# Decay matrices of the state-space heads: both directions copied out of PSUM at once, selected and exponentiated in SBUF

## What was changed

`heads_seg` issues one matmul for each direction, over 40 rows that hold the cuts, the shifts and selectors, with no mask. ScalarE copies both directions to SBUF in one instruction of 128x1024 (`head_start`). VectorE writes the backward exponents over the forward ones where the mask `later` is set (`head_select`); ScalarE takes one exponential of 128x512 in place (`head_decays`), and VectorE multiplies by C.B (`head_weights`, now one instruction). The next head's `heads_seg` waits for the copy (`ec`) where it waited for the exponentials. The second direction's part on the diagonal and the skip term D*x go to GpSimd (`own_tokens`), which adds them to `ytm`; ScalarE's `yb` products and four VectorE additions for each group are gone. GpSimd also writes the cuts and shifts to DRAM once and loads the rows of each group (`head_rows`). Left out below are the memory map, the transposes and constants of the prologue, and the removed copies to `sel`.

```diff
-            def pair_decays(hh):
-
-                r = hh % 2
+            def head_start(hh):
                 act.wait_ge(s["sm"], HPG * q + hh + 1)
                 if hh >= 2:
                     act.wait_ge(s["yd"], HPG * q + hh - 1)
-                for d in (0, 1):
-                    for b in range(LBLK):
-                        ins = act.activation(block(m[f"e{d}{r}"][:, :], b), block(S[:, d, :], b), ACT.Exp,
-                                             bias=m["shiftT"][:, b, bass.ds(q * HPG + (d * NH + hh), 1)])
-                ins.then_inc(s["em"], 1)
+                act.activation(m[f"e{hh % 2}"][:, :, :], S[:, 0:2, :], ACT.Copy).then_inc(s["ec"], 1)
+
+            def head_decays(hh):
+                act.wait_ge(s["sl"], HPG * q + hh + 1)
+                e = m[f"e{hh % 2}"][:, 0, :]
+                act.activation(e, e, ACT.Exp).then_inc(s["em"], 1)
...
                         if q is not None and 3 <= j < 7:
-                            pair_decays(2 * (j - 3))
-                        if q is not None and ci == 1:
-                            act.wait_ge(s["skip"], q * GT + GT)
+                            head_start(2 * (j - 3))
                         if ci:
                             convolved(ci - 1)
+                        if q is not None and 3 <= j < 7:
+                            head_decays(2 * (j - 3))
                         if ci or q is not None:
...
-                if q is not None and j == 1:
-                    act.wait_ge(s["yout"], q * 32 + 16)
-                    for i_ in range(GT):
-                        act.activation(m["yb"][:, i_, :], m["xfm"][:, i_, 0:NLAT], ACT.Identity,
-                                       scale=m["dsk"][:, bass.ds(q * GT + i_, 1)]).then_inc(s["skip"], 1)
                 if q is not None and 3 <= j < 7:
                     if before is None:
-                        pair_decays(2 * (j - 3))
-                    pair_decays(2 * (j - 3) + 1)
+                        head_start(2 * (j - 3))
+                        head_decays(2 * (j - 3))
+                    head_start(2 * (j - 3) + 1)
+                    head_decays(2 * (j - 3) + 1)
...
+        def head_select(dve, q, hh):
+            dve.wait_ge(s["ec"], HPG * q + hh + 1)
+            dve.memset(m["carry"][:, :], 0.0)
+            e = m[f"e{hh % 2}"]
+            dve.copy_predicated(by_block(e[:, 0, :]), m["later"][:, :, :].to_broadcast([P, LBLK, P]), by_block(e[:, 1, :])).then_inc(s["sl"], 1)
+
         def head_weights(dve, q, hh):
-            r = hh % 2
             dve.wait_ge(s["em"], HPG * q + hh + 1)
-            e0, e1 = m[f"e0{r}"][:, :], m[f"e1{r}"][:, :]
-            dve.tensor_tensor(e0, e0, e1, ALU.add).then_inc(s["mm"], 1)
-            dve.wait_ge(s["mm"], 2 * (HPG * q + hh) + 1)
-            dve.tensor_tensor(e0, e0, m["cb"][:, :], ALU.mult).then_inc(s["mm"], 1)
+            e = m[f"e{hh % 2}"][:, 0, :]
+            dve.tensor_tensor(e, e, m["cb"][:, :], ALU.mult).then_inc(s["mm"], 1)
 
         def head_out(dve, q, hh):
+            if hh == 0:
+                dve.wait_ge(s["owna"], 2 * q + 2)
...
+                h0 = 2 * (j - 3)
                 if q is not None and 3 <= j < 7:
-                    head_weights(dve, q, 2 * (j - 3))
+                    head_select(dve, q, h0)
+                    head_weights(dve, q, h0)
                     if j > 3:
-                        head_out(dve, q, 2 * (j - 3) - 1)
+                        head_out(dve, q, h0 - 1)
                 for u in range(4):
                     if q is not None and j < 3:
                         chain_vector(dve, q, 4 * j + u)
+                    if q is not None and 3 <= j < 7 and u == 3:
+                        head_select(dve, q, h0 + 1)
                     tap(u + 1)
                 if q is None:
                     for _ in range(DT_DVE.count(j)):
                         next(dt)
                 if q is not None and 3 <= j < 7:
-                    head_weights(dve, q, 2 * (j - 3) + 1)
-                    head_out(dve, q, 2 * (j - 3))
+                    head_weights(dve, q, h0 + 1)
+                    head_out(dve, q, h0)
...
-                        dve.tensor_tensor(yb, yb, S[:, i_, :], ALU.add).then_inc(s["ya"], 1)
-                    for i_ in range(GT):
-                        yb = m["yb"][:, i_, :]
-                        dve.wait_ge(s["ya"], GT * q + i_ + 1)
-                        dve.tensor_tensor(yb, yb, m["z"][:, bass.ds(q % 2, 1), i_, :].rearrange("p a t -> p (a t)"),
+                        dve.tensor_tensor(yb, S[:, i_, :], m["z"][:, bass.ds(q % 2, 1), i_, :].rearrange("p a t -> p (a t)"),
                                           ALU.mult).then_inc(s["yz"], 1)
...
+        def head_rows(pool, g):
+
+            hs = slice(g * HPG, (g + 1) * HPG)
+            for e in (0, 1):
+                for d in (0, 1):
+                    r = (2 * e + d) * HPG
+                    pool.dma_start(m["hrow"][r:r + HPG, :], cut_park[e, d, hs, :]).then_inc(s["hin"], 16)
+                    pool.dma_start(m["hsel"][HK + e * LBLK:HK + (e + 1) * LBLK, d * HPG:(d + 1) * HPG, :],
+                                   shift_park[e, d, hs, :].rearrange("h (b t) -> b h t", t=P)).then_inc(s["hin"], 16)
+
+        def own_tokens(pool, q):
+
+
+            def step(n, ins):
+                ins.then_inc(s["owns"], 1)
+                pool.wait_ge(s["owns"], 11 * q + n)
+
+            def heads(ap):
+                return ap.rearrange("p (b a) -> p b a", a=1).to_broadcast([P, LBLK, HPG])
+
+            pool.wait_ge(s["stc"], 6 * q + 2)
+            step(1, pool.tensor_tensor(by_block(m["own"][:, 0:NLAT]), by_block(m["cb"][:, :]),
+                                       ident[:, :].rearrange("p (a t) -> p a t", a=1).to_broadcast([P, LBLK, P]), ALU.mult))
+            half = P // 2
+            for n in range(7):
+                own = by_block(m["own"][:, 0:NLAT])
+                to = m["owncb"][:, 0:LBLK].rearrange("p (b a) -> p b a", a=1) if half == 1 else own[:, :, 0:half]
+                step(2 + n, pool.tensor_tensor(to, own[:, :, 0:half], own[:, :, half:2 * half], ALU.add))
+                half //= 2
+            step(9, pool.tensor_tensor(m["ownx"][:, :, :], m["dtT"][:, :, q * HPG:(q + 1) * HPG], heads(m["owncb"][:, 0:LBLK]),
+                                       ALU.mult))
+            step(10, pool.tensor_tensor(m["ownx"][:, :, :], m["ownx"][:, :, :],
+                                       m["dall"][:, q * HPG:(q + 1) * HPG].rearrange("p (a h) -> p a h", a=1)
+                                       .to_broadcast([P, LBLK, HPG]), ALU.add))
+            pool.wait_ge(s["stc"], 6 * q + 6)
+            pool.wait_ge(s["yout"], q * 32 + 16)
+            step(11, pool.tensor_tensor(m["xown"][:, :, :].rearrange("p b (h c) -> p (b h) c", c=HP),
+                                       m["xtm"][:, 0:LBLK, :].rearrange("p b (h c) -> p (b h) c", c=HP),
+                                       m["ownx"][:, :, :].rearrange("p b (h a) -> p (b h) a", a=1)
+                                       .to_broadcast([P, LBLK * HPG, HP]), ALU.mult))
+            pool.wait_ge(s["ymc"], 12 * q + 12)
+            for bs in (slice(0, 2), slice(2, 4)):
+                pool.tensor_tensor(m["ytm"][:, bs, :], m["ytm"][:, bs, :], m["xown"][:, bs, :], ALU.add)\
+                    .then_inc(s["owna"], 1)
+
         def heads_seg(pe, q, hh):
 
             if hh == 0:
                 for d in (0, 1):
                     pe.wait_ge(states_of[d], state(q, NBLK - 1))
-                pe.wait_ge(s["cbs"], q + 1)
+                pe.wait_ge(s["hcon"], 2)
+                pe.wait_ge(s["hin"], 128 * q + 128)
             else:
-                pe.wait_ge(s["em"], HPG * q + hh)
+                pe.wait_ge(s["ec"], HPG * q + hh)
             for d in (0, 1):
-                pe.matmul(S[:, d, :], m["sel"][:, d * HPG + hh:d * HPG + hh + 1].to_broadcast([P, P]),
-                          m["cuts"][:, :], start=True, stop=False)
-                ins = pe.matmul(S[:, d, :], m["identb"][:, :], m[f"neg{d}"][:, :], start=False, stop=True)
+                ins = pe.matmul(S[:, d, :], m["hsel"][0:HR, d * HPG + hh, :], m["hrow"][0:HR, :], start=True, stop=True)
             ins.then_inc(s["sm"], 1)
 
         def heads_y(pe, q, hh):
...
+                if g == 0:
+                    pool.wait_ge(s["dtl"], 1)
+                    for to, n in ((cut_park, "cuts"), (shift_park, "shifts")):
+                        pool.dma_start(to.rearrange("e d h t -> (e d h) t"), m[n][:, :]).then_inc(s["cutp"], 16)
+                    pool.wait_ge(s["cutp"], 32)
+                    head_rows(pool, g)
+                own_tokens(pool, g)
+                if g < GROUPS - 1:
+                    pool.wait_ge(s["sm"], HPG * (g + 1))
+                    head_rows(pool, g + 1)
+                if g == GROUPS - 1:
```

More of the change, by code:

```diff
@@ L66 @@
 BC0, CC0 = XBC0 + DI, XBC0 + DI + GROUPS * P
+HK = 4 * HPG
+HR = HK + 2 * (NLAT // P)
 SSM_IN = CC0 + GROUPS * P + 2 * NH
```

(56 more changed lines are left out.)

## The program it belongs to

```python
    z, xbc, dt = jnp.split(h @ w_in, ...)
    xbc = jax.nn.silu(centred_depthwise_conv(xbc, conv_w, conv_b))
    ...
    yl_f, _ = ssd_chunk_scan(xl, dtl[:, :, 0], a[0], bl, cl, sc_f)
    yl_b, _ = ssd_chunk_scan(flip(xl), flip(dtl[:, :, 1]), a[1], flip(bl), flip(cl), sc_b)
    ...
    y = (y_f + y_b + d_skip[:, None] * xs).reshape(bsz, m, SSM_D_INNER) * jax.nn.silu(z)
    y = rmsnorm(y.reshape(bsz, m, SSM_GROUPS, SSM_D_INNER // SSM_GROUPS),
                norm_w.reshape(SSM_GROUPS, -1)).reshape(bsz, m, SSM_D_INNER)
    return y @ w_out
```

## The kernel as it stood

| | |
|---|---|
| median of 3 runs | 2108.13 us (2107.93 to 2113.0) |
| the profiled execution | 2112.67 us, span 2110.9 us |
| busy over the span | TensorE 2042.1, VectorE 1275.2, ScalarE 863.3, GpSimd 113.8 us |
| granted TensorE clock | 0.996 of full speed |
| ScalarE weight split, 128x1024, mean | 1014 ns |
| ScalarE table load | 1283 ns each |
| VectorE product of two 128x512 in `head_weights` | 692 ns |

### Its profile

The page is one execution under the profiler, slowest core; times in us unless marked ns, Lnnn a source line. Parts: engine busy times, 40 slices in busy tenths (PEclk is TensorE's granted clock), DMA queues, the critical chain, the costliest instruction groups (busy, mean ns, idle before and its releaser), DMA issues.

```text
span 2110.9 us, 33676 instructions
## 1 busy us (share of the span) xinstructions
PE 2042.1 (97%) x12785; PEld 1807.2 (86%) x12800; DVE 1275.2 (60%) x1958; ACT 863.3 (41%) x1392; POOL 113.8 (5%) x175
## 2 busy tenths in 40 slices
PE   7999999999999999999999999999998999999998
PEld 5899999998889999999999878787775788888887
DVE  7665655557475773764766867777777553333335
ACT  3544433435232341332433555657384335232232
POOL 1111010010010000000000100000000000000000
PEclk9999999999999999999999999999999999999999
DMA  8422223323432432433332221312216222333332
GB/s 305 144 84 75 76 83 90 90 62 120 120 88 78 138 117 80 137 98 91 101 91 70 82 61 41 96 36 66 72 50 239 60 80 87 97 94 100 98 91 90
DMA packets 297918, 204.71 MB, mean 97 GB/s; under 512 B 5396, under 2 KB 289421, under 8 KB 296013
## 3 DMA queue, kind: packets, MB, share of 16 engines
q1 hardware_dynamic: 294349, 180.04, 29.0%
q0 software_dynamic: 3456, 23.09, 3.0%
HBM read 189.47 MB, written 13.63 MB: 96 GB/s over the span
## 4 chain that ended last, share of the span: by engine, by line
PE 80%; DVE 9%; ACT 6%; issue 3%; DMA 1%; SPq 0%; ACTq 0%; DVEq 0%; POOL 0%; POOLq 0%
PE G L328 55%; PE G L1253 13%; ACT e L2010 1%; PE S L2148 1%; PE S L886 1%; DVE acc L2179 1%; PE S L2144 1%; PE S L857 1%; DVE hlo L767 1%; DVE wlo L315 1%; PE S L465 1%; DVE hn L758 1%; ACT whi L311 1%; DMA adalo<-in_ada_w_dram 1%; PE G L449 1%
## 5 line engine op out<-in xcount | busy, mean ns | idle before, releaser
L328 PE MATMUL G<-hhi,whi 128*128 128x384 f32 (+2 forms) x1760 | 569.4, 374 | 20.3 <-DVE hlo L767 10.0
L315 DVE TENSOR_TENSOR wlo<-raw,whi 128x1024 fp32r<-128x1024 f32 (+2 forms) x213 | 248.1, 1165 | 471.6 <-ACT whi L311 470.8
L328 PE MATMUL G<-hhi,wlo 128*128 128x384 f32 (+2 forms) x1760 | 527.1, 350 | 0.0
L328 PE MATMUL G<-hlo,whi 128*128 128x384 f32 (+2 forms) x1760 | 526.2, 349 | 0.0
L311 ACT ACTIVATE whi<-raw 128x1024 fp32r<-128x1024 f32 (+2 forms) x213 | 215.9, 1014 | 721.8 <-PE G L328 587.2
L328 PEld LDWEIGHTS G<-hhi,whi 128*128 128x128 f32 x1760 | 315.5, 188 | 85.3 <-issue 37.7
L328 PEld LDWEIGHTS G<-hhi,wlo 128*128 128x128 f32 x1760 | 322.8, 188 | 20.1
L328 PEld LDWEIGHTS G<-hlo,whi 128*128 128x128 f32 x1760 | 323.2, 188 | 17.5
L328 PE MATMUL G<-mhi,whi 128*128 128x384 f32 (+2 forms) x544 | 163.6, 349 | 2.0 <-issue 0.9
L328 PE MATMUL G<-mhi,wlo 128*128 128x384 f32 (+2 forms) x544 | 162.6, 347 | 0.0
L328 PE MATMUL G<-mlo,whi 128*128 128x384 f32 (+2 forms) x544 | 162.5, 347 | 0.0
(11 more groups left out here) (360 smaller groups left out, 3020.2 us busy)
## 6 DMA issues: line engine op xcount, KB each, us to landing
raw<-in_ffn_w_in_dram SPq DMA_DIRECT2D x52, 512.0 KB, 3.9
raw<-in_ssm_w_in_dram SPq DMA_DIRECT2D x41, 512.0 KB, 4.0
raw<-in_hg_w_in_dram SPq DMA_DIRECT2D x40, 512.0 KB, 4.2
adaw<-in_ada_w_dram SPq DMA_DIRECT2D x20, 1024.0 KB, 5.3
adaf<-in_ada_w_dram SPq DMA_DIRECT2D x20, 1024.0 KB, 5.2
sraw<-in_ffn_w_in_dram SPq DMA_DIRECT2D x36, 512.0 KB, 5.1
raw<-in_ffn_w_out_dram SPq DMA_DIRECT2D x32, 384.0 KB, 3.5
raw<-in_ssm_w_out_dram SPq DMA_DIRECT2D x16, 512.0 KB, 4.1
```

The lines of the kernel that those rows point to most:

```text
L315: dve.tensor_tensor(wlo[pn.slot][:, 0:kt, :], raw[pn.slot][:, 0:kt, :], f32(whi[pn.slot][:, 0:kt, :]), ALU.subtract).then_inc(s["lo"], 1)
L328: ins = pe.matmul(G[:, tl.slot, g0:g0 + n], w[pn.slot][:, k, :], r[:, k_base + k, t0:t0 + n], start=(first and k == 0 and i == 0), stop=(l ...
```

## Timing with the edit

New time over old: 1.0104, so slower.

The changed kernel takes 2130.78 us (median of 7 runs, 2126.09 to 2144.31) against 2109.73 us before (7 runs, 2107.93 to 2113.75): a ratio of 1.0104, 95% interval 1.0082 to 1.0126. It is slower by 21 us in these medians, by 22 us in the ratio, where 10 us were forecast and 2127 us was the top of the range.

What follows compares the result with a forecast made beforehand. The prediction took TensorE to bound the kernel, with ScalarE near its limit in the first three groups. It summed 2108 + 16 (first three groups) - 4 (last group) to about 2119 us and predicted 2118 us, range 2100 to 2127.

Steps and rivals of the forecast that it cites:

- 2108 + 16 - 4: Whole kernel: 2108 us before, 16 us lost in the first three groups, 4 us regained in the last; about 2119 us.
- way to the other side: Whole kernel: cheap selection, lag absorbed by buffers, matmuls saved, half the waits gone; about 2093 us; chance of faster 0.25.
- the 14 us of matmuls: TensorE, head exponents: two matmuls instead of four save 0.44 us a head, 14 us over 32 heads.
- The main cause: Inside each head ScalarE waits for VectorE; the odd head's selection stands behind three taps, its exponential behind the selection.
- The loop: ScalarE and VectorE, each panel of the first three groups: 13.4 us, against TensorE's 11.2 (wide) or 8.4 (narrow).
- The selection, scaled from another predicated copy: VectorE, between a panel's even and odd exponentials: about 0.75 us, scaled from the 580 ns of 128x384.
- The saving on TensorE: One head's exponents hold TensorE 0.88 us; two matmuls instead of four make it 0.44 us, 14 us over 32 heads.
- the forecast's own measure: TensorE's time held by one head's exponents before the change: 0.88 us, from 1407.07 to 1407.95.
- GpSimd's addition may delay the first head a little: First head: GpSimd's addition may delay it a little; no size given.
- the 4 us that the forecast gained in the last group: Last group, no taps: copy, selection and exponential take about 2.9 us a head instead of 3.45, giving back 4 us.
- The forecast's 16 us for the first three groups: First three groups: TensorE waits for head weights in panels 4 to 7, about 5 us longer each, 16 us in all.

## Afterwards

### Why the prediction was right in direction and wrong in size

The forecast was 2118 us, 10 us slower, within 2100 to 2127 us; the kernel took 2130.78 us against 2109.73 us, 21 us slower in the medians and 22 us by the ratio of 1.0104. (The forecast's own terms, 2108 + 16 - 4, give 2120 us, not 2119 or 2118. Its way to the other side was 2093 us, though the 14 us of matmuls alone lead to 2094 us, and half of the waits would come off as well.)

**The main cause was foreseen.** The change puts a VectorE step, the selection, between two ScalarE steps of each head, and for the odd head of each panel that step stands behind three taps of the convolution. ScalarE waits up to 3.3 us for it in a panel, with its splits, copies and the next exponential behind it, and TensorE then waits for the head weights, 24.5 us in the profiled execution against 3.0 us before. With nothing changed but the selection's place in VectorE's order, after the first tap instead of the third, the kernel took 0.9997 of the time before (0.9978 to 1.0015) instead of 1.0104: 22 us. That is as much as the whole net loss, but not the whole account, since there are gains and another loss.

**The loop was sized near, in part by luck.** It was forecast at 13.4 us a panel and measured at 12.64 us, the first three groups at 5 us longer each and measured at 4.0 to 4.4 us longer (49.3 to 49.6 us against 45.2 us). The selection, scaled from another predicated copy to 0.75 us, took 0.75 us. But part of the measured loss has another cause: with GpSimd's large instructions shrunk the same groups took 47.7 to 48.3 us, 2.5 to 3.0 us longer than before. So of the 12.6 us that the three groups lost, where 16 us were forecast, the loop accounts for 8.5 us and GpSimd's work for 4.1 us.

**The saving on TensorE was hardly there.** Two matmuls fewer for each head were put at 0.44 us, 14 us in all; the final sum didn't use them, the forecast's way to the other side did. By the forecast's own measure, from the exponents' first weight load to the next product's, a head went from 0.88 to 0.66 us, and new idle time around them takes most of that back. Over the eight heads of each of the first three groups TensorE spent 10.6 us from the product ahead of a head's exponents to the one behind them, 2.3 us of it waiting for the exponentials, and spends 7.7 us now: 0.7 us a group for the matmuls, 2.3 us for the wait that is gone. In the last group 1.22 us a head became 0.99 us at full clock. That is some 4 us over all heads, not 14. With the selection early and GpSimd's large instructions shrunk the kernel took 0.9932 of the time before, 14 us less, and the groups 42.5 us instead of 45.2 us. That this is the 14 us forecast is chance: most of the gain in the groups is the vanished wait, as the two banks of PSUM come free after one copy (TensorE waits 0.2 us for it, and waited 8.5 us for the exponentials).

**The step that failed: "GpSimd's addition may delay the first head a little".** It was not sized and not in the sum. GpSimd's two additions of 128x1024 take 5.5 us, and VectorE's instructions beside them are held: a tap took 3.11 us instead of 1.02, a split 3.42 instead of 1.22. With GpSimd's product and additions shrunk to one column the ratio was 1.0025 instead of 1.0104, about 17 us. With the additions shrunk in the last group alone it was 1.0048, 12 us less. There the first head's product comes 7.43 us after its exponents where it came after 4.51 us without the additions, 2.9 us later, with TensorE standing for 3.95 us. So the 4 us that the forecast gained in the last group went: the heads took 26.0 us against 29.15 us before where the two additions were shrunk, a gain of 3 us, and 32.8 and 46.1 us in two profiled executions with the additions in place.

**The account.** In shares of the time before: +1.07% for the selection's place, +0.65% for GpSimd's large instructions once the place is right, -0.68% for what the change saves; together +1.04%. They are differences of the same ratios, so they add up by construction, and the last is net of what the selection still costs after the first tap. The forecast's 16 us for the first three groups stood for the first and the third term and came out at 8.5 us without GpSimd's part; it lacked the second.

**What stays open** is how much of the 12 us in the last group is the later head, which the profiles put at 2.9 us, and how much is the clock. The clock's part isn't shown to be the additions' doing. With the same instructions and the same wait of 3.95 us it was at half for 41 us in one profiled execution and for 10 us in another, of the kernel with the early selection. With neither the additions nor the selection, and no wait over 1.3 us, it was at half for 37.6 us. It stayed at 1.00 in the profiled execution with the additions shrunk in the last group alone, and fell before the change a little later (0.79 and 0.87 in 1650 to 1670 us). Over the timed executions the median clock was 0.991 for the changed kernel, 0.995 with the additions shrunk in the last group alone, but 0.991 again with all of GpSimd's large instructions shrunk. An estimate from the first two: 0.004 of 2130 us, some 8 of the 12 us. No run holds the clock while the wait is there.

### What to carry to other kernels

When a step moves from one engine to a chain over two, ask what stands ahead of it in the second engine's order: its own time (0.75 us) mattered little here, its place behind three taps instead of one cost 22 us over the kernel, and one changed condition gave them back. Count matmuls by the time from the work ahead of them to the work behind them: half as many took 0.93 us in place of 0.91 us in the heads that waited for nothing. Work put on a nearly idle engine is free only if it doesn't hold another one; look for an instruction of the busy engine that is longer than its own kind elsewhere. Put such side work where the stage has slack: beside the busy start of the last group two instructions cost 2.9 us by the profile and 12 us between the timed runs. And read a stage whose clock can fall from more than one execution: the same instructions took 32.8 us in one and 46.1 us in another.

### What the hardware showed that was not expected

- GpSimd held VectorE for most of its own time: 5.46 us of additions (two inputs in SBUF) lengthened two VectorE instructions with two inputs in SBUF by 4.3 us together. Ahead of the last group's heads its product of 128x2048 (4.09 us) went with a VectorE product that took 3.51 us instead of 0.72, while a VectorE product with one input in PSUM took its usual 0.68 us beside it.
- A predicated copy was held too: 2.85 us instead of 0.72 beside the second addition of the last group.
- Two executions in seven of the changed program lay 12 and 14 us above the median, both with a mean clock of 0.985 where the others had 0.989 to 0.992. In the profiled one of the two the clock was at half for 41 us in the last group's heads.
- The clock can stay at half while TensorE is busy for 10.00 us of 10: so it did from 1645 to 1675 us in the changed kernel, and from 1625 to 1645 us in the one with neither the additions nor the selection. With the early selection TensorE was as busy from 1625 to 1635 us, and the clock came back within that stretch (0.66 in it, 1.00 after).
